# A mixture-of-experts block on one core: passes of 32 tokens in four column groups, further passes of 64

## The chip, the core and the metric

One core of a Trainium2 chip runs the whole block in one launch. The metric is the device time of that launch in microseconds, with no host work in it. All arithmetic is float32, except for a few bfloat16 operands that are named below.

## What is computed

One layer of a streaming encoder on 256 tokens of 1,024 features. A first half (adaptive norm, one wide projection, a short gated convolution, sparse attention, output projection) gives a new residual `x`. The change lies in the second half, the routed experts:

```python
logits = xt @ w_router + b_router                  # 256 tokens, 32 experts
top_val, top_idx = lax.top_k(logits, 4)            # every token goes to 4 experts
gates = softmax(top_val)
# for each expert e, for the tokens that chose it:
gu = xb @ w_gate_up[e] + b_gate_up[e]              # 1024 -> 2048
x_glu = minimum(gu[:, :1024], 7); x_lin = clip(gu[:, 1024:], -7, 7)
act = x_glu * sigmoid(1.702 * x_glu) * (x_lin + 1)
y = (act @ w_down[e] + b_down[e]) * gate           # 1024 -> 1024
out[token] += y                                    # then x + g2 * out
```

The weights of one expert are 12 MiB in float32, 384 MiB for all 32. Each is used by only a few tokens. With the inputs that the reference's own `setup_inputs()` draws, the reference's router sends these numbers of tokens to experts 0 to 31:

```
 0: 2  75  64  59  21   9  36  70  47  51  16  27  55  24  26  96
16: 39   2  36  31   4  10   3  23  33  29  17  44  10  25   6  34
```

So 14 experts have more than 32 tokens, three of them (1, 7 and 15) more than 64, and none more than 96.

## The kernel before, in words

**Weights.** An expert is loaded in 12 units of 1 MiB: units 0 to 7 hold 128 rows each of gate-up (2,048 columns), units 8 to 11 hold 256 rows each of down. The ring of the front end (24 slots of 8 KB per partition, `units`) holds 12 units; the loader uses ring units 0 to 11 for every expert but the first, whose units 0 to 5 go to ring units 6 to 11 and whose units 6 to 11 go to an annex (`ov`). SyncE issues all of these loads in order, in `load_expert` (L382 to L411). Unit u of expert e+1 takes the place of unit u of expert e, and SyncE waits for that on the semaphore `w_used`, which TensorE raises once for each unit (L401). For expert 1, units 0 to 5 wait only for the front end's ring slots (`front_slot_free`, L397), units 6 to 11 for the first six steps of expert 0 (L399). So 18 units can be on the core before the first expert begins.

**A pass.** A pass handles up to 64 tokens (`SLOTS`). VectorE builds a one-hot table from the tokens' ranks (L960), TensorE gathers the tokens with it as bfloat16 matmuls (`gather`, L1343 to L1353: the activations are split in three bfloat16 parts, 48 matmuls), ScalarE copies them out (L649). `gate_up` (L1369 to L1389) puts the biases in (L1374) and then, for each unit, runs four matmuls with 64 stationary columns (the tokens) and 512 moving columns (the weights): two column groups of the array (`ps[64 * j:64 * j + 64]`), each with half of the columns, by two banks (GLU and LIN). Each such float32 matmul shows in the profile as two MATMULs. VectorE and ScalarE do the clamped SwiGLU (L975, L976, L979, L653, L985), TensorE transposes the result and the scatter table (`turn_act`, L1394, L1398), ScalarE copies them out (L657, L659), `down` (L1401 to L1418) multiplies with the down weights in two column groups, VectorE scales by the gate row `g2` on its way out (L989), and `scatter` (L1427 to L1435) adds the rows to the tokens' sums in banks 0 to 3, where they stay until the end. The gather of the next expert and the scatter of the expert before are put between `gate_up` and `transposes`, while VectorE works on the SwiGLU.

**Experts with more than 64 tokens** take another branch. Up to two leading passes handle tokens beyond 128 on their own; then a further pass for tokens 64 to 127 and the main pass go through the weights together (L1483 to L1500): each unit is used by both passes, one right after the other, and then counted in `w_used`. In the run with the profile this branch ran three times, always with two passes.

**Program shape.** `turns` (L329 to L335) writes the body of an expert out for experts 0 and 1, puts experts 2 to 30 in a hardware loop, and writes it out again for expert 31. Each engine loads the token count of the expert into a register and branches on it.

**The end.** After the last scatter VectorE and ScalarE copy the four banks of sums into `xs` and four DMAs of 256 KB write the output (L1077 to L1079, L696 to L700, L414 to L416).

Of the kernel before, what the change touches and what calls it, by code (L numbers as in the profile page):

```python
# [21 lines left out]
BF16 = mybir.dt.bfloat16  # L22
I32 = mybir.dt.int32
# [5 lines left out]
P = 128  # L29
# [14 lines left out]
SLOTS = 64  # L44
# [46 lines left out]
def hybrid_block(nc, x, c, w_ada, b_ada, norm1_g, w_in, conv_w, q_norm_g, k_norm_g, w_conv_out, w_attn_out, w_o,  # L91
                 norm2_g, w_router, b_router, w_gate_up, b_gate_up, w_down, b_down, out):
    with ExitStack() as ctx:
# [75 lines left out]
        xg = featT[:, 0:512]  # L169
        xg_o = featT[:, 512:1024]  # L170
        glu = featT[:, 1024:1536]
        sig = featT[:, 1536:2048]
        lin = work[:, 0:512]
        act_v = work[:, 512:1024]
        actT = work[:, 1024:1536]
        y = work[:, 1536:2048]
        y_o = sh2_row[:, 0:512]

        g2_half = g2_row[:, 0:BANK]
        sgT = sh2_row[:, 512:768]  # L180
        sgT_o = sh2_row[:, 768:1024]
        sg = a2_row[:, 0:256].rearrange("p (i j s) -> p i j s", i=NT, j=2)
        pick_e = a2_row[:, 256:288].bitcast(BF16)
        actT_o = a2_row[:, 352:864]
        onehot = a2_row[:, 288:352].bitcast(BF16).rearrange("p (i s) -> p i s", i=NT)
# [15 lines left out]
        lr = sb("lr", [P, NT, EXPERTS])  # L201
# [107 lines left out]
        more_gu_done = sem("more_gu_done")  # L309
        more_down_done = sem("more_down_done")  # L310
# [5 lines left out]
        GLU, LIN, AUX, YB = 4, 5, 6, 7  # L316
# [23 lines left out]
        def _(sp):  # L340
# [41 lines left out]
            def load_expert(first, group):  # L382
                e = first + group
                for u in range(EX_UNITS):
# [8 lines left out]
                    else:  # L393
# [4 lines left out]
                        elif first == 1:  # L398
                            sp.wait_ge(w_used, units_used(0, u - HALF + 1))  # L399
                        else:  # L400
                            sp.wait_ge(w_used, units_used(e - 1, u + 1))  # L401
                    if u < GU_UNITS:
                        sp.dma_start(dst, gu_src[e * GU_UNITS + u]).then_inc(done, 16)  # L403
                    else:
# [5 lines left out]
                        else:  # L410
                            sp.dma_start(dst, src).then_inc(done, 16)  # L411

            turns(sp, load_expert)
            for i in range(NT):  # L414
                sp.wait_ge(out_dve, i + 1)
                sp.dma_start(out[0, i * P:(i + 1) * P, 0:BANK], xs[:, i, 0:BANK]).then_inc(out_done, 16)  # L416

            sp.wait_ge(out_done, 16 * 2 * NT)
# [59 lines left out]
        def _(act):  # L478
# [154 lines left out]
            job_copy("mod10", g2_row[:, 0:BANK])  # L633
# [31 lines left out]
            def expert(first, group):  # L665
# [3 lines left out]
                def further_pass(joint):  # L669
# [3 lines left out]
                    if joint:  # L673
                        gate_sigmoid(main_sems, e + 1)
# [863 lines left out]
```

## Time and profile before

| | us |
|---|---|
| median of 3 runs (1318.02 to 1321.98) | 1321.35 |
| the profiled execution's own time | 1322.09 |
| its span, first to last instruction | 1320.4 |
| PE busy with matmuls | 1200.8 (91%) |
| VectorE busy | 294.5 (22%) |
| ScalarE busy | 143.9 (11%) |
| read from HBM | 461.24 MB, 350 GB/s over the span |

The span is 1.7 us shorter than the execution's own time. The profile divides the span in 40 slices of 33 us; for each it gives the busy tenths of the engines, the clock granted to TensorE, the share of the 16 DMA engines and the GB/s they moved. The chain of waits follows back from the last instruction what each step was released by; a piece called "issue" is time in which an engine waited for nothing that the profile shows. In the rows, "PE ps L1383 x64" is 64 MATMULs of line 1383 that write `ps`.

### The profile page before, as it was taken

To read this page: it belongs to the slowest core of one execution; us is meant where nothing else is said; L and a number is where in the kernel's file an instruction comes from. 1 tells how busy PE (TensorE), PEld (TensorE's weight loads), DVE (VectorE), ACT (ScalarE), POOL (GpSimd) and SP (SyncE) were. 2 spreads that over 40 slices of the span, in tenths; PEclk is the share of its full clock that TensorE was granted. 3 is DMA by queue.
4 is the path that set the end of the run, shared out by engine and by line. 5 is a ranking of instruction groups with operands and counts; after the bars stand their busy time and mean duration, and the time that the engine had idled before them with its cause. 6 is when DMAs were issued, how large, how long until landed. Compare 5 with 4: busy or idle time off the path is not lost.

```text
span 1320.4 us, 17496 instructions
## 1 busy us (share of the span) xinstructions
PE 1200.8 (91%) x6824; PEld 529.6 (40%) x6825; DVE 294.5 (22%) x627; ACT 143.9 (11%) x274; POOL 40.3 (3%) x33
## 2 busy tenths in 40 slices
PE   4899999988987999898999989999998888898887
PEld 2548788643332333333334323334332233333332
DVE  0183755351020112020112110212111112111111
ACT  2112341031010001010001000101000001000000
POOL 2500000030000000000000000000000000000000
PEclk9899999978998999998999998999999999999999
DMA  9955776755466999997999999899999999999996
GB/s 318 378 187 191 255 255 259 294 215 193 153 231 238 416 417 417 416 369 288 417 417 417 419 418 418 318 419 418 418 417 419 417 417 417 417 419 417 419 417 277
DMA packets 100392, 462.86 MB, mean 351 GB/s; under 512 B 8139, under 2 KB 9207, under 8 KB 67491
## 3 DMA queue, kind: packets, MB, share of 16 engines
q1 hardware_dynamic: 98400, 460.15, 87.4%
q10 hardware_dynamic: 1810, 1.38, 0.3%
q0 software_dynamic: 144, 0.79, 0.2%
q8 instruction: 29, 0.48, 0.1%
q14 instruction: 9, 0.07, 0.0%
HBM read 461.24 MB, written 1.05 MB: 350 GB/s over the span
## 4 chain that ended last, share of the span: by engine, by line
PE 66%; DMA 15%; SPq 11%; issue 3%; DVE 3%; ACT 2%; DVEq 0%; ACTq 0%
PE ps L1383 24%; PE ps L1411 14%; DMA ring<-in_w_gate_up 13%; PE ps L1096 10%; SPq L411 5%; SPq L403 5%; PE ps L1432 3%; PE ps L1350 3%; PE ps L1172 3%; PE ps L1202 2%; DMA ring<-in_w_ada 2%; PE ps L1394 1%; ACT work L657 1%; PE ps L1374 1%; PE ps L1139 1%
## 5 line engine op out<-in xcount | busy, mean ns | idle before, releaser
L1383 PE MATMUL ps<-ring,featT 128*64 128x512 f32 x2224 | 507.0, 603 | 35.6 <-DMA ring<-in_w_gate_up 32.6
L1383 PEld LDWEIGHTS ps<-ring,featT 128*64 128x64 f32 x2224 | 155.0, 138 | 370.5 <-issue 264.9
L1411 PE MATMUL ps<-ring,work 128*64 128x512 f32 x992 | 224.4, 597 | 13.1 <-ACT work L657 13.1
L975 DVE TENSOR_SCALAR featT<-ps 128x512 f32<-128x512 f32 x35 | 24.2, 692 | 530.4 <-PE ps L1383 530.1
L1411 PEld LDWEIGHTS ps<-ring,work 128*64 128x64 f32 x992 | 70.1, 137 | 144.9 <-issue 125.1
L1096 PE MATMUL ps<-featT,ring 128*128 128x256 f32 x480 | 109.4, 387 | 5.6 <-DVE featT L762 5.6
L653 ACT ACTIVATE featT<-featT 128x512 f32<-128x512 f32 x35 | 22.1, 631 | 780.5 <-DVE featT L975 780.5
L1096 PEld LDWEIGHTS ps<-featT,ring 128*128 128x128 f32 x480 | 91.6, 193 | 20.3 <-DVE featT L762 6.1
L989 DVE TENSOR_TENSOR work<-ps,g_row 128x512 f32<-128x512 f32 x32 | 22.1, 692 | 263.1 <-PE ps L1411 263.1
L1432 PE MATMUL ps<-work,sh_row 64*128 64x512 f32 x256 | 63.6, 615 | 0.8 <-DVE work L989 0.8
L1350 PEld LDWEIGHTS ps<-a_row,modacc 128*128 128x128 bf16 x1120 | 49.9, 99 | 35.8 <-issue 24.5
L1350 PE MATMUL ps<-a_row,modacc 128*128 128x64 bf16 x1120 | 54.2, 195 | 7.6 <-DVE a_row L960 7.6
L1350 PE MATMUL ps<-a_row,g_row 128*128 128x64 bf16 x560 | 51.7, 195 | 0.0
L725 DVE SCALAR_TENSOR_TENSOR modacc<-ring,vec,modacc 128x512 f32<-128x512 f32 x56 | 42.1, 751 | 1.8
L1172 PE MATMUL ps<-ring,featT 128*128 128x512 f32 x96 | 41.6, 593 | 0.0
L1374 PE MATMUL ps<-work,a_row 96*64 96x512 bf16 x140 | 22.5, 410 | 20.1 <-issue 18.0
L1350 PEld LDWEIGHTS ps<-a_row,g_row 128*128 128x128 bf16 x560 | 36.2, 99 | 0.0
L649 ACT ACTIVATE featT<-ps 128x512 f32<-128x512 f32 x35 | 21.0, 599 | 98.2 <-PE ps L1350 94.3
L1432 PEld LDWEIGHTS ps<-work,sh_row 64*128 64x128 f32 x256 | 22.0, 186 | 21.4 <-issue 18.3
L1394 PE MATMUL ps<-ident,work 128*128 128x128 f32 x140 | 22.9, 286 | 6.5 <-DVE work L985 6.5
L1411 PE MATMUL ps<-ring,a_row 128*64 128x512 f32 x96 | 26.2, 614 | 1.8 <-ACT work L657 1.8
L1202 PE MATMUL ps<-ring,featT 128*128 128x512 f32 x64 | 27.8, 592 | 0.0
(201 smaller groups left out, 647.5 us busy)
## 6 DMA issues: line engine op xcount, KB each, us to landing
ring<-in_w_gate_up SPq DMA_DIRECT2D x254, 1024.0 KB, 19.0
ring<-in_w_down SPq DMA_DIRECT2D x123, 1024.0 KB, 21.7
ring<-in_w_ada SPq DMA_DIRECT2D x12, 2048.0 KB, 10.9
ring<-in_w_in SPq DMA_DIRECT2D x10, 2048.0 KB, 11.2
ring<-in_w_o SPq DMA_DIRECT2D x2, 2048.0 KB, 11.2
ov<-in_w_down SPq DMA_DIRECT2D x4, 1024.0 KB, 11.8
ring<-in_w_conv_out SPq DMA_DIRECT2D x1, 2048.0 KB, 8.9
ring<-in_w_attn_out SPq DMA_DIRECT2D x1, 2048.0 KB, 8.0
```

Of the source, the lines that this page charges most:

```text
L403: sp.dma_start(dst, gu_src[e * GU_UNITS + u]).then_inc(done, 16)
L411: sp.dma_start(dst, src).then_inc(done, 16)
L725: ins = dve.scalar_tensor_tensor(out=acc, in0=w, scalar=silu_c[:, k:k + 1], in1=acc, op0=ALU.mult, op1=ALU.add)
L1096: ins = pe.matmul(ps[:, 4 + j % 2, n * T:(n + 1) * T], w[:, k, at:at + P], src[:, k, :], start=(k == 0), stop=(k == kc - 1))
L1172: ins = pe.matmul(bank, hT[:, k, n * P:(n + 1) * P], w[:, k, :], start=(k == 0), stop=(k == KC - 1))
L1202: ins = pe.matmul(bank, mT[:, k, i * P:(i + 1) * P], w[:, k % 4, half * BANK:(half + 1) * BANK], start=(k == 0), stop=(k == KC - 1))
L1350: ins = pe.matmul(ps[:, AUX, k * SLOTS:(k + 1) * SLOTS], h[:, i, k * P:(k + 1) * P], onehot[:, i, :], start=(n == 0), stop=(n == 5))
L1374: pe.matmul(ps[64 * j:64 * j + 64, bank, :], pick_e[0:96, :], bias3[:, at + j * BANK:at + (j + 1) * BANK], start=True, stop=False, skip_gr ...
L1383: ins = pe.matmul(ps[64 * j:64 * j + 64, bank, :], src[:, k * SLOTS:(k + 1) * SLOTS], w[:, o:o + BANK], start=False, stop=(k == KC - 1), s ...
L1394: ins = pe.transpose(ps[:, banks[0], k * P:(k + 1) * P], act_v[:, k * P:(k + 1) * P], ident[:])
L1411: ins = pe.matmul(ps[64 * j:64 * j + 64, bank, :], src[:, k * P + half * SLOTS:k * P + (half + 1) * SLOTS], w[:, c % 2, j * BANK:(j + 1) * ...
L1432: ins = pe.matmul(ps[:, 2 * i + j, :], rows_t[64 * j:64 * j + 64, i * P:(i + 1) * P], src[64 * j:64 * j + 64, :], start=False, stop=last, ...
```

## The change

`SLOTS` goes from 64 to 32, and the array is used in four column groups of 32 stationary columns. Every float32 matmul of gate-up still moves 512 columns (2 x 256: a quarter of the gate columns and the same quarter of the linear ones, so that a bank holds both), those of down move 256.

- An expert with up to 32 tokens has one pass of 32. With more, two passes of 32 go through each unit together, one right after the other (`first_passes(2)`).
- Tokens beyond 64 take further passes of 64 (two of 32 together), after the first passes are done (`further_passes`). They use the same 12 units again. For such an expert a unit is free for the next load only when the last further pass has used it. A new semaphore `further_used` counts those uses; VectorE computes, once, a row `units_before` with the number of such uses up to each expert, and SyncE reads its entry for expert e-1 into a register before it loads the units of expert e.
- `gather` now always fetches up to 64 tokens for an expert's first passes. With two passes, the gather of the next expert comes after `down`.
- The residual, the down biases and the scatters write quarters of the columns: 256 moving columns, four row groups of 32 (scatter) instead of two of 64.
- `turns` gets a parameter: on SyncE experts 0 and 1 are still written out, on the other engines only expert 0; the loop covers experts 1 to 30 there.
- ScalarE copies the `g2` row into four quarters (5 copies instead of 3) before the router of the second half of the tokens.

```diff
-SLOTS = 64
+SLOTS = 32
+PAIR = 2 * SLOTS
+GROUPS = P // SLOTS
+COLS = D // GROUPS
...
-        def turns(eng, body):
-            body(0, 0)
-            body(1, 0)
-            with eng.Fori(0, EXPERTS - 3) as group:
-                body(2, group)
+        def turns(eng, body, alone=1):
+            for e in range(alone):
+                body(e, 0)
+            with eng.Fori(0, EXPERTS - 1 - alone) as group:
+                body(alone, group)
             body(EXPERTS - 1, 0)
...
             def load_expert(first, group):
                 e = first + group
+                if first:
+                    if first == 1:
+                        sp.wait_ge(units_before_ready, 1)
+                    before_e = sp.value_load(units_before[0:1, bass.ds(sp.snap(e - 1), 1)], min_val=1,
+                                             max_val=1 + EX_UNITS * EXPERTS * (T // PAIR - 1))
+                    sp.reg_mov(further, before_e)
+                if first > 1:
+                    sp.reg_mov(used, units_used(e - 1, 1))
...
                         elif first == 1:
+                            sp.wait_ge(further_used, further)
                             sp.wait_ge(w_used, units_used(0, u - HALF + 1))
                         else:
-                            sp.wait_ge(w_used, units_used(e - 1, u + 1))
+                            sp.wait_ge(further_used, further)
+                            sp.wait_ge(w_used, used)
...
+                    if u < EX_UNITS - 1 and (first > 1 or first == 1 and u >= HALF):
+                        sp.reg_add(further, further, 1)
+                        if first > 1:
+                            sp.reg_add(used, used, 1)
...
+            a, b = further_sums
+            own = slice(EXPERTS, 2 * EXPERTS)
+            for row in (a, b):
+                sum_step(dve.memset(row[:, 0:EXPERTS], 0.0))
+            sum_step(dve.tensor_scalar(a[:, own], counts[:], PAIR, None, ALU.is_gt))
+            for p in range(2, T // PAIR):
+                sum_step(dve.scalar_tensor_tensor(out=a[:, own], in0=counts[:], scalar=p * PAIR, in1=a[:, own],
+                                                  op0=ALU.is_gt, op1=ALU.add))
+            for step_size in (1, 2, 4, 8, 16):
+                sum_step(dve.tensor_tensor(b[:, own], a[:, own], a[:, EXPERTS - step_size:2 * EXPERTS - step_size],
+                                           ALU.add))
+                a, b = b, a
+            dve.tensor_scalar(units_before, a[:, own], EX_UNITS, 1, ALU.mult, ALU.add).then_inc(units_before_ready, 1)
...
+                with dve.If(count > SLOTS):
+                    tables(2)
+                    swiglu(2)
+                    dve.wait_ge(w_used, units_used(e, EX_UNITS))
+                    evacuate_y(main_sems, y, 2)
+                    with dve.Fori(1, T // PAIR) as p:
+                        with dve.If(count > p * PAIR):
+                            v = dve.snap(more) + 1
+                            build_onehot(more_sems, onehot_o, e, bass.ds(p * PAIR + 1, PAIR))
+                            dve.wait_ge(sg_T, e + 1)
+                            build_scatter(more_sems, e, [bass.ds(p * PAIR + 1 + SLOTS * b, SLOTS) for b in range(2)])
...
+                    pick_next()
...
+            def gate_up_unit(w, k, src, bank):
+                for g in range(GROUPS):
+                    ins = pe.matmul(gu_bank(bank, g), src, w[:, :, columns(g)], start=False, stop=(k == KC - 1),
+                                    skip_group_check=True)
+                return ins
...
+            def down_chunk(w, c, b, src):
+                at = b * COLS + (c % 2) * P + (c // 2) * SLOTS
+                for g in range(GROUPS):
+                    ins = pe.matmul(ps[group_rows(g), YB, b * COLS:(b + 1) * COLS], src[:, at:at + SLOTS],
+                                    w[:, c % 2, columns(g)], start=(c == 0 and b == 0), stop=(c == KC - 1),
+                                    skip_group_check=True)
+                return ins
...
+                def further_passes():
                     v = pe.snap(more) + 1
-                    gather(more_sems, v)
+                    gather(more_sems, onehot_o, v)
+                    pe.wait_ge(sgT_ready, e + 1)
                     pe.wait_ge(more_sems["xg_ready"], v)
+                    gate_up(2, first, group, further_used)
+                    turn_act(more_sems, 2, v)
+                    pe.wait_ge(more_sems["actT_ready"], v)
+                    pe.wait_ge(y_ready, e + 1)
+                    down(2, first, group, further_used)
+                    pe.wait_ge(more_sems["y_ready"], v)
+                    pe.wait_ge(more_sems["sgT_ready"], v)
+                    for b in range(2):
+                        scatter(y_o[:, b, :], sgT_o[:, b * T:(b + 1) * T])
+                    pe.reg_add(more, more, 1)
...
+                def first_passes(n):
+                    gate_up(n, first, group, w_used)
+                    if n == 1:
+                        gather_next()
+                    if first:
+                        scatter_first(e)
+                    else:
+                        turn_gates()
+                    turn_act(main_sems, n, e + 1)
+                    if not first:
+                        down_biases()
+                    pe.wait_ge(actT_ready, e + 1)
+                    down(n, first, group, w_used)
...
                 with pe.If(count > SLOTS):
+                    first_passes(2)
+                    with pe.Fori(1, T // PAIR) as p:
+                        with pe.If(count > p * PAIR):
+                            further_passes()
                     gather_next()
+                    pe.wait_ge(y_ready, e + 1)
+                    pe.wait_ge(sgT_ready, e + 1)
+                    scatter(y[:, 1, :], sgT[:, T:2 * T])
                 with pe.Else():
+                    first_passes(1)
...
             turns(pe, expert)
-            scatter(main_sems, y, sgT, EXPERTS, last=True)
+            scatter_first(EXPERTS, last=True)
```

## Rows read from the trace of the kernel before

**Rows 1.** The page's 40 slices of 33 us: GB/s that the DMA engines moved.

```profile
GB/s 318 378 187 191 255 255 259 294 215 193 153 231 238 416 417 417 416 369 288 417 417 417 419 418 418 318 419 418 418 417 419 417 417 417 417 419 417 419 417 277
```

**Rows 2.** Stretches: length, busy (x instructions) by engine, clock, DMA share, GB/s.

```profile
328.00:345.00 17.00, 14.04 (x103) 5.43 (x104) 1.62 (x5) 0.60 (x1) 0.00 (x0) 0.92 0.01 3
345.00:410.00 65.00, 54.14 (x276) 19.62 (x274) 8.60 (x19) 3.60 (x7) 0.00 (x0) 0.89 0.57 198
...
580.00:610.00 30.00, 25.02 (x150) 9.73 (x148) 2.31 (x6) 0.60 (x1) 0.00 (x0) 0.89 0.61 216
...
830.00:860.00 30.00, 27.92 (x175) 11.53 (x175) 4.78 (x14) 2.46 (x6) 0.00 (x0) 1.00 0.83 307
870.00:1300.00 430.00, 393.36 (x2371) 139.86 (x2369) 62.82 (x143) 29.43 (x56) 0.00 (x0) 1.00 1.02 418
...
1306.00:1308.00 2.00, 1.89 (x10) 0.75 (x12) 0.00 (x0) 0.33 (x2) 0.00 (x0) 1.00 0.51 203
```

**Rows 3.** Chain of waits, one single-pass expert: start us, us, what.

```profile
458.81 13.73 PE ps L1383 x64
472.55 1.51 PE ps L1350 x48
...
477.25 7.09 PE ps L1411 x32
484.33 0.43 PE ps L1374 x4
```

**Rows 4.** Weight loads of L1139, four column groups (32 stationary, 512 moving columns).

```profile
20.95 0.12 PEld L1139 LDWEIGHTS ps<-ring,vec 128*32 128x32 f32 x4 [0.31 <-issue]
21.38 0.12 PEld L1139 LDWEIGHTS ps<-ring,vec 128*32 128x32 f32 x4 [0.31 <-issue]
```

**Rows 5.** Groups by line and form: count, busy us, mean ns.

```profile
L1096 PE MATMUL ps<-featT,ring 128*128 128x256 f32 x480 | 109.4, 387 | 5.6 <-DVE featT L762 5.6
L1096 PEld LDWEIGHTS ps<-featT,ring 128*128 128x128 f32 x480 | 91.6, 193 | 20.3 <-DVE featT L762 6.1 <-issue 1.5
```

**Rows 6.** Chain of waits, experts 0 and 1.

```profile
303.45 15.46 PE ps L1383 x64
...
322.68 5.73 PE ps L1340 x8
328.42 8.29 PE ps L1411 x32
...
342.26 25.78 PE ps L1383 x120
...
394.37 8.89 issue
```

**Rows 7.** VectorE in order of time, from the last down matmul of expert 6.

```profile
536.87 0.69 DVE L989 TENSOR_TENSOR work<-ps,g_row 128x512 f32<-128x512 f32 x1 [8.87 <-PE ps L1411]
539.02 0.42 DVE L960 TENSOR_SCALAR a_row<-iota,rank 128x64 bf16<-128x64 f32 x2 [1.46 <-issue]
```

**Rows 8.** Chain of waits, the gather of expert 7's further pass, and after it.

```profile
539.49 2.76 PE ps L1350 x48
...
542.92 1.06 PE ps L1374 x8
```

**Rows 9.** Chain of waits, from expert 7 to 8 and from 15 to 16.

```profile
594.64 4.98 issue
...
850.77 0.56 PE ps L1374 x4
```

**Rows 10.** VectorE in order of time, the last step of the gates.

```profile
298.77 0.37 DVE L1007 TENSOR_REDUCE gate<-prod 128x32 f32<-128x128 f32 x1
```

**Rows 11.** Time from issue to landing of L403.

```profile
DMA to landing us min/median/max: 4.7/18.9/26.9
```

**Rows 12.** The end, in order of time.

```profile
1313.25 0.69 DVE L989 TENSOR_TENSOR work<-ps,g_row 128x512 f32<-128x512 f32 x1 [8.53 <-PE ps L1411]
...
1316.01 0.69 DVE L1079 COPY xs<-ps 128x512 f32<-128x512 f32 x1 [0.17 <-PE ps L1432]
```

More of the change, by code:

```diff
@@ L1338, in down_biases, with gather @@
                 for i in range(NT):
-                    for half in range(2):
-                        pe.matmul(ps[:, 2 * i + half, :], gT[:, i * P:(i + 1) * P], bd[:, half * BANK:(half + 1) * BANK],
-                                  start=False, stop=False, skip_group_check=True)
-            def gather(sems, v):
+                    for g in range(GROUPS):
+                        pe.matmul(sum_part(i, g), gT[:, i * P:(i + 1) * P], bd[:, columns(g)], start=False, stop=False,
+                                  skip_group_check=True)
+            def gather(sems, table, v):
+                slots = table.shape[2]
                 pe.wait_ge(sems["onehot_ready"], v)
@@ L1349, in gather @@
                         for i in range(NT):
[L1350 to L1351 removed]
+                            ins = pe.matmul(ps[:, AUX, k * slots:(k + 1) * slots], h[:, i, k * P:(k + 1) * P],
+                                            table[:, i, :], start=(n == 0), stop=(n == 5))
                             n += 1
@@ new lines, in down_unit, with down @@
+            def down_unit(first, group, c):
+                w = wait_unit(first, first + group, GU_UNITS + c // 2).rearrange("p (a n) -> p a n", a=2)
+                if first == EXPERTS - 1 and c == KC - 1:
+                    pe.wait_ge(last_landed, 16)
+                return w
+            def down(n, first, group, used):
+                for c in range(KC):
+                    w = down_unit(first, group, c)
+                    for b in range(n):
+                        ins = down_chunk(w, c, b, actT)
+                    if c % 2:
+                        ins.then_inc(used, 1)
@@ L1420, in add_residual @@
             def add_residual():
                 for i in range(NT):
-                    for half in range(2):
-                        pe.matmul(ps[:, 2 * i + half, :], ident[:], xs[:, i, half * BANK:(half + 1) * BANK], start=False,
-                                  stop=False, skip_group_check=True)
-            def scatter(sems, src, rows_t, v, last=False):
-                pe.wait_ge(sems["y_ready"], v)
-                pe.wait_ge(sems["sgT_ready"], v)
+                    for g in range(GROUPS):
+                        pe.matmul(sum_part(i, g), ident[:], xs[:, i, columns(g)], start=False, stop=False,
+                                  skip_group_check=True)
```

389 lines of the change are left out of this document (173 added, 216 removed).

## The prediction

> **What bounds the kernel now.** I began with the slices of the page. From the 14th slice on the DMA engines move 415 to 419 GB/s, with three dips, at slices 18 and 19, at 26, and at the end [rows 1]. By stretches [rows 2], 430 us in a row run at 418 GB/s with the DMA engines busy throughout, so a unit of 1 MiB (1.049 MB) takes 2.51 us and an expert's 12 units 30.1 us. TensorE is the second engine: once its units are there, an expert with one pass takes it 484.76 - 458.81 = 25.95 us [rows 3]: gate-up 13.7, 4.7 to the first down matmul, down 7.1, biases 0.4. So an ordinary expert waits for DMA, and less TensorE work in it buys nothing by itself. What can be won is DMA idle time, and the tail behind the last byte. The stretches show the idle time: from 328 to 345 us nothing moves; from 345 to 410 the rate is 198 GB/s, which is 65 x (1 - 198/418) = 34 us lost; 580 to 610 loses 14.5 us and 830 to 860 loses 8.0 us. These are experts 1, 7 and 15, the three with over 64 tokens (by their places, and because 35 passes were run: 2,240 MATMULs of L1383 at 64 each). The last byte lands at about 1307.0 (203 GB/s for two us is one us at full rate), 13.4 us before the end of the span.
>
> The loader can be one expert ahead. Of 384 units, 24 are there when it first stops, at 328 us; the other 360 hang on TensorE giving units back. So the sum is: when does the first unit of expert 1 come back, 359 x 2.51 us, what is lost on the way, and the tail.
>
> **The array in four groups.** Does it run four groups at once? L1139 does: four weight loads of 32 columns every 0.43 us, the four matmuls of 512 columns with them [rows 4]; a float32 matmul is two such records. So a unit costs a pass of 32 tokens 0.86 us and two passes 1.71 us, as much as a pass of 64 costs now (13.7/8). Down moves 256 columns, where four loads must fit in 0.21 us. No row shows that form. The nearest are L1096, where 256 moving columns and a full 128-column load of 193 ns take 109.4/480 = 0.23 us [rows 5], and the 0.12 us that four short loads take [rows 4]. From below the slot is the streaming, 0.21 us, from above streaming plus load, 0.33. I take 0.21, since a longer load is hidden in L1096. Two passes of down are then 7.1 us, as one of 64 now; one pass 3.5. In the Trainium skill, "TensorE: Matmul & The Clock Gate", Part 3, says that a weight load overlaps running matmuls only if it is for another row group, which column groups are not; by that every slot would be longer by the load. The rows of L1139 speak against it: a slot there is the bare streaming time.
>
> An expert with one pass then takes TensorE about 14.5 us, one with two 0.4 + 13.7 + 4.7 + 7.1 + 1.5 (the gather, no longer inside the 4.7) + 1.0 (half of the scatter's work, its row groups now four) = 28.4 us, still under 30.1. Even at the 1.2 GHz level a one-pass expert (29 us) stays under. These parts cost and bring nothing where DMA is the limit; the loader's slack of a full ring covers them.
>
> **Expert 0.** Gate-up halves, 15.5 to 7.7 us; the stretch to the down biases goes from 3.8 to about 2.4 (its VectorE work is on half the columns); the biases stay at 5.7, streaming the same columns; down halves to 4.1 [rows 6]. Expert 1's gate-up starts at 303.4 + 7.7 + 2.4 + 5.7 + 4.1 + 0.4 = 323.8, not at 342.3: its first gather is already done, too.
>
> **SyncE's moved wait.** The first six units of expert 1 now stand behind `units_before_ready`: eleven small VectorE steps after the gates, which are done at 299.1 [rows 10], each at most as long as that reduction (0.37, of 128 partitions; I take 0.25), and a register load, so 302.7, where today they go out while the front end ends. The 12 units then land until 302.7 + 4.7 + 11 x 2.51 = 335.0. Expert 1's down wants its first at 342. The cost is nothing; were DMA not idle there anyway, it would be six units, 15 us. The per-unit register steps come while a full ring is queued. ScalarE's two more copies (under 1 us) precede the router's second half; within 1 us either way.
>
> **Expert 1.** Its units come back only in the further pass, so they are held during all of the first passes. From 323.8: gate-up 13.7, gap 4.7, down 7.1; then the table for the further pass, 2.6 us from the end of down (536.87 to 539.49 today, the same steps [rows 7, 8]); gather and copy 3.4 [rows 8]; biases 0.6; first unit 1.7. That is 33.8 us, so the first unit comes back at 357.6. Today loads start again at 345 [rows 2], but then each unit takes 3.4 us (25.78/7.5 [rows 6]) and the down units come only after a pause; now they come back every 1.7 us, faster than DMA takes them. With an empty queue a load lands after 4.7 us, the shortest seen [rows 11]: 362.3. The remaining 359 x 2.51 = 901.1 give 1263.4, if nothing is lost.
>
> **Experts 7 and 15.** Count from the landing F of the last unit before theirs. Unit 7 lands at F + 20.1, its step ends at 21.8, down starts at 26.5 and ends at 33.6, the table, gather and copy take until 39.6, biases and first unit until 41.9. The load issued then lands at 46.6; without a stall it had landed at 32.6. So each loses 14.0 us, where today they lose 14.5 and 8.0. "One by one" comes too late here, as the first passes hold everything.
>
> **Behind each of the three** the next expert (2, 8, 16, all two-pass) starts late. The further pass ends at F + 65.7; two scatters, the gather and one more scatter bring 71.0, and the first unit of the next expert is used at 73.1, while DMA finishes its queue at 74.2; a load takes 4.7, so 1.1 us is lost, 3 in all. And there are jumps. After expert 1 TensorE waits 8.9 us for nothing visible, after 7 5.0 us, after 15 none [rows 6, 9]. The new code jumps back to the head of the loop at the same points, so each can lose between 0 and 8.9. The 8.9 also held the first entry of the loop and a jump into the other branch, which the new code doesn't make there. I take the middle of the other two, 2.5 each, 7.5 in all.
>
> **The tail.** Expert 31 (34 tokens) has two passes. From the last landing T: unit 7 at T - 10.0, its step to -8.3, down from -3.6 to 3.5, the copy 0.7, two scatters 2.0, then the copies out: the second one starts 0.8 later, and from its start to the end are 4.4 us today [rows 12]. T + 11.4, against 13.4. Adding 1,024-byte rows in the output DMA I cost at nothing (1 MB at the end).
>
> **Sum.** 1263.4 + 28 + 3 + 7.5 = 1301.9, + 11.4 = 1313.3 span, + 1.7 around it = 1315.0, against 1322.1 of the profiled execution: 7.1 less. The median of the runs shown is 0.7 lower than that execution, so 1314.
>
> **Rivals.**
> (a) The jumps cost nothing, as after expert 15: 7.5 less, 1307.
> (b) No change. All three jumps cost 5.0 and the pauses of the further passes each put TensorE at its lower clock for some microseconds, as after expert 1's wait today. That is 7.5 + some 1 us at each of three: 1322 to 1325 with both, 1319 to 1322 with one. For it: the 5.0 was met in a loop that had already run.
> (c) Slower, by code. Place: the way from the further pass through the rest of the loop and back to its head. The loop's body on TensorE grows from about 1,300 instructions (three parts of 324, 648, 324, counting a load and a matmul for each record) to 1,800 (576, 704, 128, 400). If it is now too long to stay resident, expert 16 stalls as well and each stall is like the longest row, 8.9: 26.7 instead of 7.5, 1333. It decides against the change from about 18.5 us on. Against it: the experts in the loop whose branch stays the same show no such gap today [rows 3]. The Trainium skill, "Runtime: NRT & Kernel Launch", section on instruction fetch mechanics, gives TensorE room for 2,048 instructions and says that a taken branch to code that isn't there stops execution for a fetch; 1,800 and the control code come close to that.
> (d) Slower, by weight loads. If 0.12 us is added to every slot, gate-up and down of two passes take 3.8 us more each: 8 in expert 1, 5 each in 7 and 15, 8 behind each of the three, 4 in the tail, some 45 us: 1359. Against it speak [rows 4, 5].
> (e) That freed TensorE time shortens every expert (10 us each) would need an idle DMA; 418 GB/s excludes it.
>
> **Chances.** The sum 0.50, with 1307 to 1322 as its own range; (a) 0.13, (b) 0.19, (c) 0.13, (d) 0.05. A measurement of this kernel tells 0.3%, 4 us, from no change. Faster: most of the sum (0.43), (a), a little of (b): 0.58. Same: the rest of the sum and most of (b): 0.22. Slower: (c), (d), a bit of (b): 0.20. The range takes in (a) with some slack and (c): 1304 to 1334.
>
> **What would show it.** Right: four L1383-like loads per 0.43 us; gate-up of expert 1 from 324; DMA idle from 335 to about 358 and 418 GB/s after; 14 us idle each near experts 7 and 15; two-pass experts of 28 to 29 us; last byte near 1302. Wrong: slots of down over 0.21 us, DMA dips behind other two-pass experts, waits at the loop's head, or a rate under 418.

## The result, and the profile after

The changed kernel takes 1493.1 us (median of 4, 1491.0 to 1497.9) beside 1319.7 for the kernel before on the same chip: a ratio of 1.132, 95% interval 1.128 to 1.136. It is slower by 173 us where I had forecast 5 to 7 us faster. Its profiled span is 1496.1 us.

The page of the changed kernel, GB/s by slice and the queue that brings instructions (packets, MB, share):

```profile
GB/s 325 342 169 226 241 255 307 44 338 151 225 305 306 268 415 365 27 313 315 206 257 420 414 364 392 272 235 260 417 334 418 416 419 416 371 417 409 386 419 244
q8 instruction: 137, 2.24, 0.7%
```

The dips are no longer three, as in [rows 1]: from the 9th to the 28th slice only a few reach 415 and over. The instruction queue brought 137 packets of 16,384 bytes each; before it was 29. What TensorE waited for in the changed kernel (us in total, times, longest):

```profile
PE ps L1433 <- issue: 150.3, 28, 12.7
PE ps L1410 <- issue: 71.1, 13, 7.2
```

L1433 is the bias step, the first work of an expert; L1410 is the gather behind the further part. "Issue" is time with no release that the profile shows. Together that is 221 us (29 in e3_short below). Thirteen of the 30 experts in TensorE's loop have more than 32 tokens, and the second row has 13 waits. Two of these experts in the chain of waits:

```profile
647.90 8.82 PE ps L1471 x128
656.71 0.02 issue
...
657.48 2.01 PE ps L1502 x32
659.49 0.51 issue
660.00 1.57 PE ps L1410 x48
661.57 1.08 PE ps L1502 x16
662.65 10.25 issue
672.89 0.62 PE ps L1433 x3
673.51 1.82 issue
...
695.34 8.80 PE ps L1471 x128
704.14 7.13 issue
711.28 2.74 PE ps L1410 x48
714.02 2.02 PE ps L1502 x16
716.04 7.51 issue
```

Down ends at 656.7 in expert 7's further part: its scatters follow at once, then the gather of the next expert, then 10.3 us of nothing at the jump back to the head of the loop, and 1.8 more behind it. The next expert (8, two passes) has nothing to do in the further part: 7.1 us at the jump over it, and 7.5 at the loop's head. Experts with one pass in a row do not wait. While TensorE waits, code arrives. The instruction queue in 662.7 to 672.8 us, then in 716.1 to 723.5:

```profile
q8 instruction: 4, 0.07, 3.6%
q8 instruction: 3, 0.05, 4.3%
```

Behind 300 us, each of the 31 waits for issue that are longer than 1.5 us (222 us together) has one to five such packets on the queue, and no packet comes from 1115 to 1225 us, where TensorE has no such wait. The stretches (columns as in [rows 2]), first 600 to 760, then 1115 to 1245 us, in which experts 19 to 23 run, all with one pass:

```profile
600.00:760.00 160.00, 112.14 (x1328) 49.77 (x1320) 18.22 (x41) 8.65 (x15) 0.00 (x0) 0.86 0.59 232
1115.00:1245.00 130.00, 95.11 (x972) 32.40 (x972) 14.45 (x49) 7.95 (x19) 0.00 (x0) 0.83 1.02 418
```

418 GB/s against 232: a two-pass expert has only 30.1 - 28.4 = 1.7 us of room under the DMA engines, so most of its wait turns into DMA idle time. Counted from the landings of the units, the last byte arrives at 1479.7, where 364.0 for the first load behind expert 1 plus 359 x 2.51 us would be 1265.1: 215 us were lost where the prediction had 38.5.

The parts ahead of the first jump went as forecast. Chain of waits, experts 0 and 1 (changed kernel):

```profile
305.20 9.35 PE ps L1438 x60
...
326.34 13.79 PE ps L1438 x128
...
344.36 8.69 PE ps L1471 x128
...
357.12 13.78 PE ps L1438 x128
```

Expert 1's gate-up starts at 326.3 (forecast 323.8) and that of its further pass at 357.1, so the first unit comes back at 358.8 (forecast 357.6).

### The profile page after: what moved, and what is told of

It is laid out like the page before. It is cut to its first block, busy times and chain, and to the rows that moved or that the text cites. A ratio compares the mean times of both kernels' runs of the same rounds, so it can differ in the third digit from the quotient of the medians.

```text
span 1496.1 us, 26411 instructions
## 1 busy us (share of the span) xinstructions
PE 1097.0 (73%) x10752; PEld 541.7 (36%) x10756; DVE 282.2 (19%) x672; ACT 140.7 (9%) x276; POOL 40.1 (3%) x33
## 4 chain that ended last, share of the span: by engine, by line
PE 53%; issue 17%; DMA 15%; SPq 9%; DVE 5%; ACT 1%; DVEq 0%; ACTq 0%
PE ps L1438 17%; DMA ring<-in_w_gate_up 13%; PE ps L1471 11%; PE ps L1145 9%; SPq L421 5%; PE ps L1410 4%; SPq L429 3%; PE ps L1221 3%; PE ps L1502 3%; PE ps L1251 2%; DMA ring<-in_w_ada 2%; PE ps L1433 1%; PE ps L1456 1%; ACT work L691 1%; DVE work L1014 1%
## 5 line engine op out<-in xcount | busy, mean ns | idle before, releaser
L1438 PE MATMUL ps<-ring,featT 128*32 128x512 f32 x3312 | 427.6, 659 | 68.3 <-DMA ring<-in_w_gate_up 68.2
L1438 PEld LDWEIGHTS ps<-ring,featT 128*32 128x32 f32 x3312 | 102.5, 118 | 366.0 <-issue 206.0
L1471 PE MATMUL ps<-ring,work 128*32 128x256 f32 x3264 | 204.3, 407 | 25.7 <-DMA ring<-in_w_down 17.3
L1471 PEld LDWEIGHTS ps<-ring,work 128*32 128x32 f32 x3264 | 106.8, 117 | 114.5 <-DMA ring<-in_w_down 24.7
L1008 DVE TENSOR_SCALAR featT<-ps 128x256 f32<-128x256 f32 (+1 forms) x35 | 19.4, 555 | 633.6 <-PE ps L1438 633.6
L1433 PE MATMUL ps<-work,a_row 96*32 96x512 bf16 x208 | 23.6, 479 | 152.6 <-issue 150.3
L1410 PE MATMUL ps<-a_row,modacc 128*128 128x64 bf16 x1120 | 70.6, 215 | 74.5 <-issue 71.1
L1410 PEld LDWEIGHTS ps<-a_row,modacc 128*128 128x128 bf16 x1120 | 63.0, 113 | 102.6 <-issue 97.7
L687 ACT ACTIVATE featT<-featT 128x256 f32<-128x256 f32 (+1 forms) x35 | 18.2, 520 | 791.5 <-DVE featT L1008 791.5
L1433 PEld LDWEIGHTS ps<-work,a_row 96*32 96x32 bf16 x208 | 5.5, 98 | 170.8 <-issue 170.2
L1026 DVE TENSOR_TENSOR work<-ps,g_row 128x256 f32<-128x256 f32 (+1 forms) x32 | 17.3, 542 | 258.3 <-PE ps L1471 258.3
L1502 PE MATMUL ps<-work,sh_row 32*128 32x256 f32 x736 | 61.9, 458 | 4.1 <-issue 4.1
L1410 PE MATMUL ps<-a_row,g_row 128*128 128x64 bf16 x560 | 64.7, 214 | 0.0
L1502 PEld LDWEIGHTS ps<-work,sh_row 32*128 32x128 f32 x736 | 38.9, 216 | 21.0 <-issue 16.7
L1410 PEld LDWEIGHTS ps<-a_row,g_row 128*128 128x128 bf16 x560 | 42.8, 113 | 0.0
L1221 PE MATMUL ps<-ring,featT 128*128 128x512 f32 x96 | 41.6, 593 | 0.0
## 6 DMA issues: line engine op xcount, KB each, us to landing
ring<-in_w_in SPq DMA_DIRECT2D x10, 2048.0 KB, 11.4
```

The source lines that it names most:

```text
L1221: ins = pe.matmul(bank, hT[:, k, n * P:(n + 1) * P], w[:, k, :], start=(k == 0), stop=(k == KC - 1))
L1410: ins = pe.matmul(ps[:, AUX, k * slots:(k + 1) * slots], h[:, i, k * P:(k + 1) * P], table[:, i, :], start=(n == 0), stop=(n == 5))
L1433: pe.matmul(gu_bank(bank, g), pick_e[0:96, :], rows3[:, :, columns(g)], start=True, stop=False, skip_group_check=True)
L1438: ins = pe.matmul(gu_bank(bank, g), src, w[:, :, columns(g)], start=False, stop=(k == KC - 1), skip_group_check=True)
L1471: ins = pe.matmul(ps[group_rows(g), YB, b * COLS:(b + 1) * COLS], src[:, at:at + SLOTS], w[:, c % 2, columns(g)], start=(c == 0 and b == 0 ...
L1502: ins = pe.matmul(sum_part(i, g), rows_t[group_rows(g), i * P:(i + 1) * P], src[group_rows(g), :], start=False, stop=last, skip_group_chec ...
```

## The experiments

My theory after the result: TensorE's code for one turn of the loop no longer stays with the engine, and blocks of it are fetched again for each two-pass expert. Counted in the built programs, the loop's body is 1,334 TensorE instructions before and 1,840 after (5 + 582 for two passes, 2 + 710 for the further part, 2 + 131 for the gather and the scatter, 406 for the single pass, 2). The main rival is that the new passes themselves, or the number of branches, cost the time.

**Shorter body.** e3_short cuts the further pass to one pass of 32, which would leave out tokens 97 to 128 of an expert (none has so many here), on TensorE as shown and likewise on VectorE and ScalarE. The body is 1,536.

```diff
-                    gather(more_sems, onehot_o, v)
+                    gather(more_sems, onehot_o[:, :, 0:SLOTS], v)
...
-                    gate_up(2, first, group, further_used)
+                    gate_up(1, first, group, further_used)
...
-                    down(2, first, group, further_used)
+                    down(1, first, group, further_used)
```

> The further pass is cut to one pass of 32 (tokens 65 to 96, all that these inputs have; tokens 97 to 128 of an expert would be left out), with the same loops and branches around it: TensorE's loop body falls from 1,842 to 1,538 instructions. Code theory (the body no longer stays resident, so jumps wait for a fetch): the 7 us behind down and the 7 to 13 us at the head of each two-pass expert vanish, under 40 code fetches, 1305 to 1330 us. Rival (the changed work itself is slow: four column groups, clock, SyncE's register waits): only some 10 us in each of three experts go, 1455 to 1490 us.

**The same, with dead code.** e4_short_padded is e3_short with 152 matmuls that never run (some 300 instructions), behind the further pass; body 1,843. e5_pad100 (1,638) and e6_pad200 (1,740) have 50 and 101 in the place of 152.

```diff
                         scatter(y_o[:, 0, :], sgT_o[:, 0:T])
+                    with pe.If(count > 2 * T):
+                        for _ in range(152):
+                            pe.matmul(ps[:, AUX, 0:BANK], zeros_b[:], ones_b[0:1, 0:1].broadcast_to([1, BANK]), start=True,
+                                      stop=True, skip_group_check=True)
```

> e3_short with 303 instructions behind a branch that is never taken, inside the further pass: 1,845 in the body, no instruction more is run by an expert but one branch in three of them. Code theory: the waits are back, over 100 fetches, 1465 to 1495 us. Rival: as e3_short within 3 us.

> e3_short with 100 instructions behind the never-taken branch: a loop body of 1,638 on TensorE (e3_short 1,536, the change 1,840). Code theory with a sharp edge: as e3_short, 1300 to 1315 us and under 40 fetches. If the wait grows with every instruction instead: 1350 to 1370 us.

> The same with 202 instructions: 1,740. If the edge lies above, 1300 to 1315 us; if below, as the change, 1460 to 1490 us and over 100 fetches. A value between them would speak for a gradual cost, 1400 to 1420 us.

**Branches.** e2_one_jump puts one branch around the loop of further passes on TensorE, so that a two-pass expert makes one jump there.

```diff
-                    with pe.Fori(1, T // PAIR) as p:
-                        with pe.If(count > p * PAIR):
-                            further_passes()
+                    with pe.If(count > PAIR):
+                        with pe.Fori(1, T // PAIR) as p:
+                            with pe.If(count > p * PAIR):
+                                further_passes()
```

> The changed kernel with one branch around TensorE's loop of further passes, so that a two-pass expert jumps over them once and not three times forward and twice back; the body stays at 1,845 instructions. If length alone counts: 1480 to 1500 us. If the hops over the further passes make the fetches: the wait behind down falls from 7 to under 4 us, 1420 to 1460 us.

**Dead code in the kernel before.** e1_before_padded has 505 never-run instructions in the branch for many tokens (in the loop for tokens beyond 128, where none are); body 1,839.

```diff
                             pe.reg_add(more, more, 1)
+                            with pe.If(count > 2 * T):
+                                for _ in range(252):
+                                    pe.matmul(ps[:, AUX, 0:BANK], zeros_b[:], ...
```

> The kernel before with 505 never-run instructions in its leading pass (body 1,334 to 1,839), nothing else. Code theory: waits where the path changes (into and out of experts 7 and 15), 5 to 10 us each, and none in runs of single-pass experts: 1325 to 1355 us. Rival (nothing to do with length): 1320 us.

| kernel | body | median us | ratio to before (95%) | packets |
|---|---|---|---|---|
| changed kernel | 1,840 | 1493.1 | 1.132 (1.128 to 1.136) | 137 |
| e3_short | 1,536 | 1307.9 | 0.992 (0.989 to 0.994) | 24 |
| e5_pad100 | 1,638 | 1310.6 | 0.994 (0.991 to 0.996) | 25 |
| e6_pad200 | 1,740 | 1338.6 | 1.015 (1.010 to 1.019) | 47 |
| e4_short_padded | 1,843 | 1479.3 | 1.121 (1.117 to 1.124) | 137 |
| e2_one_jump | 1,840 | 1482.0 | 1.125 (1.121 to 1.128) | 137 |
| e1_before_padded | 1,839 | 1334.4 | 1.011 (1.006 to 1.016) | 34 |

Some 300 instructions that never run cost 171 us, and bring back all 137 packets. That shows the cause: neither the passes nor the branches, but the place that code takes. From 420 to 1230 us the changed kernel fetched 90 packets, e3_short none. One branch fewer gives back 11 us of 173: in e2_one_jump the 13 waits at L1410 fall from 71.1 to 51.7 us, those at L1433 rise from 150.3 to 160.2. (The front end, which the edit doesn't touch, was 6 us shorter in this profiled execution; last section.) e3_short, e4_short_padded, e5_pad100 and e2_one_jump came out in the range of the code theory or of length alone. e6_pad200, with two executions only, lies in none of its three ranges: its packets behind 380 us come around experts 1, 7 and 15 and at the end, not at every two-pass expert. So the edge is neither sharp nor does each instruction cost the same. TensorE's waits in e3_short and in e4_short_padded:

```profile
PE ps L1433 <- issue: 18.1, 27, 5.9
...
PE ps L1410 <- issue: 11.2, 13, 1.0
```

```profile
PE ps L1433 <- issue: 152.5, 27, 12.8
PE ps L1410 <- issue: 89.4, 13, 7.4
```

The same 13 waits, 0.9 us each in the one and 6.9 in the other. But e1_before_padded, as long as the changed kernel, is only 1% slower. It is in its theory's range, but the extra is one wait of 16.8 us for L1350, at the entry to expert 7's further pass, with four packets on the queue. Length alone can't be the rule, and two runs asked for it.

**Where the length is.** e11_pad_single puts the same never-run code behind the single pass; e12_before_padded_more has 801 in the kernel before (the loop of e1_before_padded with `range(400)`), body about 2,130.

```diff
                 with pe.Else():
                     first_passes(1)
+                    with pe.If(count > 2 * T):
+                        for _ in range(152):
```

> The kernel of e3_short (its further passes are one pass of 32 in place of two, so tokens 97 to 128 of an expert would be left out) with the same 303 never-run TensorE instructions as e4_short_padded, but behind the single-pass branch in place of inside the further part: the loop body is again 1,843 instructions long, the jump that a two-pass expert takes over the further part is as short as in e3_short. Theory A (length alone: what lies between the first and the last instruction of the body must stay, wherever the length is): as slow as e4_short_padded, 1470 to 1490 us, some 137 packets of code. Theory B (the jump over the further part is the one that is too long): as fast as e3_short, 1302 to 1315. Theory C (what counts is the number of 16 KB blocks that one iteration runs and reads ahead of): between the two, with another number of packets than 137.

> The kernel before, with 801 never-run TensorE instructions in the further part of its loop body in place of the 505 of e1_before_padded: the body is 2,135 instructions long, more than the 2,048 of 256 per 16 KB packet times eight. Theory A (length alone): every one of 30 iterations fetches code, 5 to 10 us each, 1450 to 1600 us and over 100 packets. Theory C (a body may be of any length where the blocks that an iteration runs are few, some 620 instructions here): within 10 us of e1_before_padded, 1325 to 1345, and under 50 packets.

e11_pad_single took 1509.0 us (ratio 1.143, 1.130 to 1.155, two executions) with 171 packets, e12_before_padded_more 1319.3 (1.000, 0.996 to 1.004) with 34, a little under its range of 1325 to 1345. Its six executions are not alike: four took 1317.0 to 1319.9, one 1329.4, and the profiled one 1336.5. That one has a wait of 17.3 us at the entry to expert 7's further pass, as e1_before_padded has. What the four shorter ones did there isn't known. So theories A and B both fall: the longest body of all costs one such wait at most, not 170 us, and a short jump over the further part doesn't help. Theory C is right in that the number of packets changes with the place of the dead code, and wrong in its time: e11_pad_single was slower than anything I had named. In its chain an expert with one pass that follows one with two waits too, as at 509, behind expert 4, beside those with two, at 420 and 433 (behind expert 5, with one pass again, there is no wait):

```profile
420.77 5.40 issue
...
433.53 8.16 issue
...
509.23 12.89 issue
```

A reading that fits all bodies run, and was argued from them but not tested by a run of its own: the store holds about eight blocks of 256 instructions and drops the one that was fetched first; blocks ahead of the running code are fetched too, run or not. 13 two-pass experts share 137 - 29 = 108 packets more, 8 for each, though such an expert runs 722 instructions, some 3 to 4 blocks. If the whole body lies in the store (up to 1,638 here) nothing is fetched a second time; if it doesn't, what counts is how many blocks a turn touches: an ordinary expert of the kernel before runs some 340 instructions in two pieces (not the 620 of my expectation, which was miscounted), and those stay, however far the jump between them (but for the one wait at expert 7). The Trainium skill, "Runtime: NRT & Kernel Launch", section on instruction fetch mechanics, describes such a store for TensorE: first in, first out, 2,048 instructions, refilled in blocks of 16 KB. The packet size agrees with it. The limit found, between 1,638 and 1,740, lies some 300 to 400 under the 2,048, which the reading puts down to the blocks fetched ahead. The same section of the Trainium skill also says that a taken branch stalls when its target isn't in the current window of two blocks; there the measurement decides, for e12_before_padded_more jumps over some 1,790 instructions at nearly every expert and fetches nothing from 618 to 1298 us. Which blocks are read ahead no run here shows.

**The further passes alone.** e7_no_further leaves out the further passes, that is 11, 6 and 32 tokens of experts 1, 7 and 15 (`PAIR` in the count of further passes becomes `2 * T`, and the loops over them go); body 1,124.

```diff
-                    with pe.Fori(1, T // PAIR) as p:
-                        with pe.If(count > p * PAIR):
-                            further_passes()
```

> The changed kernel without further passes: tokens beyond the 64th of experts 1, 7 and 15 are left out (11, 6 and 32 tokens), and no unit is held for a second use; body 1,124. The units' hold theory: expert 1's first unit comes back near 326 instead of 358 us and nothing is lost at 7 and 15, so the last byte lands near 1235 and the time is 1250 to 1262 us. If the further passes cost only their TensorE time, hidden under DMA: 1290 to 1305 us.

1256.5 us (0.953, 0.949 to 0.956), in the range of the hold theory and 51 us under e3_short. So much the three further passes cost even when the code fits, and the loader's hold with them.

**A version for any count.** e8_general does the further passes by 32, as many as an expert needs; body 1,538. e9_tail is the same without the single-pass branch for expert 31, which lies behind the loop. e10_early_six is e8_general with SyncE's wait for `units_before_ready` moved behind expert 1's first six loads.

```diff
-                    with pe.Fori(1, T // PAIR) as p:
-                        with pe.If(count > p * PAIR):
-                            further_passes()
+                    with pe.If(count > PAIR):
+                        with pe.Fori(2, T // SLOTS) as p:
+                            with pe.If(count > p * SLOTS):
+                                further_passes()
```

```diff
-                with pe.Else():
-                    first_passes(1)
+                if first < EXPERTS - 1:
+                    with pe.Else():
+                        first_passes(1)
```

```diff
-                if first:
+                def load_before():
                     if first == 1:
                         sp.wait_ge(units_before_ready, 1)
...
+                if first > 1:
+                    load_before()
...
+                    if first == 1 and u == HALF:
+                        load_before()
```

> A version for any token counts: further passes of 32 (experts 1, 7 and 15 need one each), one branch around their loop, body 1,538. Code theory: as e3_short within 5 us, 1300 to 1312 us, faster than the kernel before by 0.5 to 1.2%. Rival (the extra trips through the loop of further passes, six of 32 where there were three of 64, delay TensorE): 1315 us or more.

> The kernel of e8_general, with the single-pass branch of expert 31, the one behind the loop, removed on every engine: its leading pass is always of two passes of 32. For its 9 tokens nothing changes in the number of tokens stored; the second pass of 32 works on padding. Theory (the tail of about 20 us where 11.4 was forecast holds jumps to code that is fetched): one jump fewer behind the last byte, but down of two passes in place of one, 7.1 us for 5.7: 3 to 4 us less than e8_general, some 1298, and one wait for issue of about 2 us gone from the end of the chain. Rival (the tail is long by TensorE's low clock alone): no gain, 1302 to 1305, since more matmuls run behind the last byte.

> The kernel of e8_general, with one edit: SyncE's wait for the units given back stands behind the first six loads of expert 1's successor units instead of ahead of them. Theory (the prediction's step that the moved wait costs nothing, as the units' buffers come free only when the further passes give them back): within 2 us of e8_general, 1300 to 1304. Rival (the wait holds back transfers that had buffers free): 6 units of 2.51 us come earlier at the first expert with further passes, up to 15 us less, about 1287.

e8_general: 1301.8 us (0.986, 0.984 to 0.989), in the range of the code theory. e9_tail: 1299.6 (0.984, 0.980 to 0.988), the best version for any input. Its expectation is wrong in one point: expert 31 has 34 tokens, not 9, so it runs two passes in both kernels and only the jump over the branch goes. The time from the last landing to the end falls from 16.2 to 13.3 us. The end of the chain in e8_general, then in e9_tail:

```profile
1288.59 1.15 PE ps L1504 x16
1289.74 3.77 issue
1293.51 1.82 PE ps L1504 x16
```

```profile
1280.94 8.83 PE ps L1475 x128
...
1290.54 2.00 PE ps L1506 x30
1292.54 0.98 issue
1293.52 0.71 PE ps L1506 x2
```

The medians differ by less than their intervals; the row shows where the 3 us went.

e10_early_six: 1310.7 (0.991, 0.988 to 0.994), 9 us more than e8_general on another chip and 11 more than e9_tail on the same one, neither of the two forecasts. In the profiled execution the order of the loads is not the cause. The six loads did go out early, and the pause between landings before the first unit back was longer by as much (35.8 us in place of 25.1). But this execution's front end, which the edit doesn't touch, ended 5.6 us later (219.9, not 214.3), and from there to the landing of the first load behind expert 1 it is 143.3 us against 142.6. The last byte is 6.6 us later, and the tail is 1.9 us longer, since its two passes of down (8.70 us for 7.16) ran partly at the lower clock: that is all of the 8.5 us between the two profiled spans. So the theory's mechanism held and its "within 2 us" didn't. That the other four executions (1304.9 to 1311.4) had the same late front end is not shown.

**The passes as changed, in a body that fits.** e13_always_two is the changed kernel without the single-pass branch for all but expert 0 (body some 1,430); e14_general_two is e8_general with the same edit.

```diff
-                with pe.If(count > SLOTS):
+                with (pe.If(count > SLOTS) if first == 0 else nullcontext()):
...
-                with pe.Else():
-                    first_passes(1)
+                if first == 0:
+                    with pe.Else():
+                        first_passes(1)
```

> The changed kernel with its further passes of 64 kept as they are, and the single-pass branch removed on TensorE, VectorE and ScalarE for every expert but expert 0: an expert with up to 32 tokens runs two passes, the second on padding. TensorE's loop body is some 1,430 instructions long in place of 1,840. Theory (the loss is code fetches alone, and the change's own steps are as forecast): the sum of the prediction without its 7.5 us of jumps, some 1300 to 1312 us, about 25 packets of code and no dip of the GB/s outside experts 1, 7 and 15; two-pass experts of 28.4 us hide under the 30.1 of the DMA engines. Rival (the further passes of 64, or the two passes of ordinary experts, cost time by themselves, as they are what e3_short had less of): above 1330, TensorE over 30.1 us for an expert.

> The kernel of e8_general (further passes of 32 for any count) with the single-pass branch removed as in e13_always_two; loop body of some 1,130 instructions. Theory: as e8_general or a little less, since DMA is the limit and TensorE stays busier, so its clock stays up in the tail: 1295 to 1303. Rival (single passes were worth something, as slack behind the stalls of experts 1, 7 and 15): 1305 to 1315.

e13_always_two: 1381.7 (1.047, 1.044 to 1.051), e14_general_two: 1308.7 (0.992, 0.989 to 0.995). The first is 70 us above the upper end of my theory, as its rival had it, with no code fetched for TensorE between 387 and 1340 us. The second is in the range of its rival too. The chain of e13_always_two shows one expert after the other, and its waits no DMA:

```profile
604.83 13.78 PE ps L1440 x128
...
622.83 7.11 PE ps L1473 x128
629.95 0.81 issue
630.76 1.57 PE ps L1412 x48
632.33 1.08 PE ps L1504 x16
633.95 13.79 PE ps L1440 x128
```

An expert takes TensorE 633.95 - 604.83 = 29.1 us (up to 30.5 where part of it ran at the lower clock), against 30.1 for the DMA engines. When everything has two passes, TensorE gains 1 us per expert at most, so it never makes up the 30 us of a further pass of 64: at experts 7 and 15 nothing lands for 31.4 and 26.9 us, where e3_short has 14.2 and 14.3; from 850 to 1300 us the DMA engines move 407 GB/s, not 418; and 36.9 us of work are left behind the last byte, where e8_general has 16.2. e14's further pass is shorter and it nearly catches up (17.4 and 17.6 at the two experts). So single passes are worth having for the room they leave, not for themselves. This kernel doesn't answer how fast the change would be with room for its code and its single passes, and I didn't run one: that stays open. From e3_short (1307.9) and the 14 us between e4_short_padded and the changed kernel I estimate 1308 to 1322.

## Why the prediction was wrong

**The step that failed is "jumps", 2.5 us at each of three experts, 7.5 in all.** I priced the jumps by [rows 6, 9], where they came at the three experts that change branches, and took the middle. They came at all 13 two-pass experts of the loop, in two or three places each: 221 us of waits (29 in e3_short, where the code fits), 17 for each on average (in the chain above 0.5 + 10.3 + 1.8 = 12.6 for expert 7, and 7.1 + 7.5 for expert 8). Rival (c) named the mechanism and nearly the count of instructions, but let it act at three experts and gave 1333. What I wrote against it, that the experts whose branch stays the same show no gap today [rows 3], was evidence about experts that run 340 instructions of 1,334. A two-pass expert now runs 722 of 1,840, in three pieces; no row of before showed such a path, and the bound for its price should have been at each of the 13, not at three.

**The other steps.**
- DMA as the bound, 2.51 us for a unit: held wherever TensorE was in time (418 GB/s in 1115 to 1245, and in e3_short from 850 to 1250 with a granted clock of 0.85 on average).
- Four groups at once, down's slot of 0.21 us: held. Two passes of down take 7.16 us at full clock (e3_short, 32 slots of 0.22; chain of waits), 8.7 to 8.8 where part of it ran at 1.2 GHz. Rival (d) is out.

```profile
339.19 7.16 PE ps L1471 x128
```

- Expert 0 and the start of expert 1: 326.3 for 323.8 in the changed kernel, 321.2 in e3_short. First load behind expert 1 landed: 364.0 for 362.3.
- SyncE's moved wait costs nothing: held in the profiled execution of e10_early_six.
- Hold at experts 7 and 15, 14.0 us each: in e3_short 11.7 and 11.8 (nothing lands for 14.2 and 14.3, less 2.5 for a unit), in the changed kernel hidden in the larger loss.
- A two-pass expert of 28.4 us: 29.1 in e13_always_two, 0.8 of it at the jump over the further part. I took "still under 30.1" as enough. It is enough in the steady state, but it decides how fast a delay is made up.
- The tail, 11.4 us behind the last byte: 16.4 in the changed kernel, 17.8 in e3_short, 13.3 in e9_tail. I had put no code fetch there and the full clock. e9_tail's rows above show 1.7 us more for down at the lower clock, 1.0 of fetch and 0.7 in the scatters; its other steps were 1.5 shorter than forecast. The last byte of the kernel before landed at 1308.6, not at about 1307.0, so its tail was 11.8, not 13.4 (the sum doesn't use it).

## What to carry to other kernels

Count the instructions of a loop's body on the engine that has most of them, and count again after an edit; dead branches count as well. Here a TensorE loop with alternating paths ran free at 1,638 instructions, and against its version of 1,536 it lost 2% at 1,740 and 13% at 1,843. Where the dead code lies matters as well: a loop of some 2,130 whose usual path is short lost one wait of 17 us at most. The number of packets on the instruction queue tells it at a glance. And where a transfer is the bound by a small margin only, ask how long the second engine needs to make up one delay: 1 us an expert was too little for a delay of 30.

## What the hardware showed that I had not expected

- A wait for code mostly costs 7 to 13 us at one jump here. A packet itself takes about 1.2 us (0.7% of 16 engines' 1496 us over 137 packets), so the wait is mostly not its transfer. Several blocks come in one wait: two packets, 2.9 us apart, go with the wait of 7.1 us at 704, four start during that of 10.3 us at 663. What the rest of the time goes to, and whether the packets queue behind the weights, I didn't test.
- The front end, whose code is the same in all kernels up to there, splits at about 40 us: a step late in it (L1232 of the changed kernel) starts at 211.3 to 213.4 us in some profiled executions (e3_short 211.5) and at 217.5 to 218.1 in others (before and after). One VectorE operation at 40 us, in the changed kernel and then in e3_short:

```profile
40.09 4.05 DVE vec L788
```

```profile
39.90 0.18 DVE vec L788
```

GpSimd is busy in both at that time; what makes the one wait I didn't test. TensorE, idle for that long, then starts its next matmuls at a granted clock of 0.50 (46 to 50 us, changed kernel), where e3_short has 1.00. So 5 to 6 us between two kernels here may have nothing to do with what was edited, as 5.6 of the 8.5 us between the profiled executions of e8_general and e10_early_six had not.
